# Feed-forward steps of the first and last tile issued beside other stages, in a three-sublayer block on eight cores

## What was changed

The first 14 steps a and b of tile 1's first feed-forward move from beside the first tile's items into the first tile's input projection (groups 21 to 34). The first 20 steps a and b of tile 6's second feed-forward move from beside the last tile's items into the last tile's input projection (from group 9), whose 12 gate groups (z) now come first, as in the other tiles, with the norm of tile 6 beside them. The last 9 steps o of that feed-forward are kept back and issued around the last norm, behind the output projection. The remaining feed-forward steps are spread over the 64 slots of the items. The squares for tile 6's final norm, that norm and its output steps move into the last feed-forward. The moved pairs take Silu in one ScalarE instruction instead of the three (Exp, Ln, Exp) used beside the items.

```diff
@@ -31,6 +31,11 @@
 NSLOTS = 64
 
 
+EARLY0 = 7
+EARLY7 = 10
+KEPT = 9
+
+
 class Sig:
 
 
@@ -50,9 +55,13 @@
     return [("o", t, f, dc, p) for dc in range(KC) for p in range(3)]
 
 
-def silu_by_exp(t, f):
-
-    return f == 0 or t == NT - 2
+def silu_by_exp(t, f, j):
+
+    if (t, f) == (1, 0):
+        return j >= EARLY0
+    if (t, f) == (NT - 2, 1):
+        return j >= EARLY7
+    return f == 0
 
 
 def z_steps(t, i):
@@ -75,18 +84,10 @@
 
 
 def in_proj_steps(t):
-    z = [z_steps(t, i) for i in range(3)]
-    if t < NT - 1:
-        gate = z[0] + z[1] + z[2]
-        for n in range(12):
-            gate[min(n + 2, 11)].append(("zs",) + gate[n][0][1:])
-        out = gate + conv_steps(t)
-    else:
-        for g in z:
-            for n in range(4):
-                g[n].append(("zs",) + g[n][0][1:])
-        c = conv_steps(t)
-        out = c[:12] + z[0] + c[12:16] + z[1] + c[16:20] + z[2] + c[20:]
+    gate = [g for i in range(3) for g in z_steps(t, i)]
+    for n in range(12):
+        gate[min(n + 2, 11)].append(("zs",) + gate[n][0][1:])
+    out = gate + conv_steps(t)
     out[-1] += [("cs", t, 19), ("xt", t, 3), ("xt", t, 7)]
     return out
 
@@ -145,16 +146,22 @@
                     L.append(("nh", 1, 0, n - 12))
                 if n in (29, 31, 33, 35):
                     L.append(dts[n // 2 - 14])
+                if 21 <= n < 21 + 2 * EARLY0:
+                    L.append(ffn_in_steps(1, 0)[n - 21])
         elif t == NT - 1:
             nhs = norm_apply(t - 1, 2)
+            early = ffn_in_steps(t - 1, 1)[:2 * EARLY7]
             for n, g in enumerate(groups):
-                L += g
+                if 0 <= n - HEAD < len(early):
+                    L.append(early[n - HEAD])
                 if n == 2:
-                    L.append(("nm", t - 1, 2))
-                if n >= 20 and n % 2 == 0:
-                    L.append(nhs[n // 2 - 10])
-                if n in (24, 26, 28, 30):
-                    L.append(dts[n // 2 - 12])
+                    L += g[:1] + [("nm", t - 1, 2)] + nhs[:2] + g[1:]
+                else:
+                    L += g
+                if 3 <= n < 9:
+                    L.append(nhs[n - 1])
+                if n in (22, 24, 26, 28):
+                    L.append(dts[n // 2 - 11])
         else:
             head = groups[:HEAD]
             nhs = norm_apply(t - 1, 2)
@@ -183,13 +190,21 @@
 
         ft, ff = (t + 1, 0) if t + 1 < NT else (t - 1, 1)
         ffn = ffn_in_steps(ft, ff) + ffn_out_steps(ft, ff)
+        kept = []
+        if t == 0:
+            ffn = ffn[2 * EARLY0:]
+        elif t == NT - 1:
+            kept = ffn[len(ffn) - KEPT:]
+            ffn = ffn[2 * EARLY7:len(ffn) - KEPT]
+
+        at = {max(k, k * NSLOTS // len(ffn)): s for k, s in enumerate(ffn)}
         ys = y_steps(t - 1) if 0 < t < NT - 1 else []
         for sl in range(max(NSLOTS, len(ffn))):
-            if sl < len(ffn):
-                s = ffn[sl]
+            if sl in at:
+                s = at[sl]
                 L.append(s)
-                if s[0] == "o" and s[4] == 2:
-                    L.append(("sq", ft, 1 if ff == 0 else 3, s[3]))
+                if s[0] == "o" and s[4] == 2 and t < NT - 1:
+                    L.append(("sq", ft, 1, s[3]))
             if t == 0 and sl % 3 == 1 and sl // 3 < 16:
                 L.append(("ada", 20 + sl // 3))
             if t == 0 and sl == 50:
@@ -200,8 +215,6 @@
                 L.append(("fs", t - 1))
             if ys and sl >= 9 and sl % 6 == 3 and (sl - 9) // 6 < 8:
                 L += ys[(sl - 9) // 6]
-        if t == NT - 1:
-            L.append(("fs", t - 1))
 
         nhs = norm_apply(t + 1, 1)
         for n, (dc, p) in enumerate([(dc, p) for dc in range(KC) for p in range(2)]):
@@ -214,12 +227,19 @@
             if p == 1:
                 L.append(("sq", t, 2, dc))
     t = NT - 1
-    L += [("nm", t, 2)] + norm_apply(t, 2)
+    L += kept[:3] + [("nm", t, 2)]
+    nhs = norm_apply(t, 2)
+    for n in range(max(8, KEPT - 3)):
+        L += kept[3 + n:4 + n] + nhs[n:n + 1]
     ys = y_steps(t - 1)
     for n, s in enumerate(ffn_in_steps(t, 1)):
         L.append(s)
-        if n % 5 == 4 and n // 5 < 8:
-            L += ys[n // 5]
+        if n < 8:
+            L.append(("sq", t - 1, 3, n))
+        if n == 9:
+            L.append(("fs", t - 1))
+        if n >= 12 and n % 3 == 2 and (n - 14) // 3 < 8:
+            L += ys[(n - 14) // 3]
     for s in ffn_out_steps(t, 1):
         L.append(s)
         if s[4] == 2:
...
@@ -1086,7 +1106,7 @@
                 _, t, f, j = s
                 e.wait_ge(p_a.sem, p_a[t, f, j])
                 th_free(e, s)
-                if silu_by_exp(t, f):
+                if silu_by_exp(t, f, j):
                     e.activation(out=th[:, j % 2, :], in_=bank(s), func=AF.Exp, scale=-1.0).then_inc(a_e.sem, 1)
                     e.wait_ge(a_e.sem, a_e[t, f, j])
...
```

More of the change, by code:

```diff
@@ L575, in build_program @@
         a_h = sig("a_h", K("nh"))
-        a_e = sig("a_e", K("a", lambda s: silu_by_exp(s[1], s[2])))
-        a_ln = sig("a_ln", K("a", lambda s: silu_by_exp(s[1], s[2])))
-        a_th = sig("a_th", [s[1:] for s in P.steps if s[0] == "b" and silu_by_exp(s[1], s[2]) or s[0] == "a" and not silu_by_exp(s[1], s[2])])
+        a_e = sig("a_e", K("a", lambda s: silu_by_exp(s[1], s[2], s[3])))
+        a_ln = sig("a_ln", K("a", lambda s: silu_by_exp(s[1], s[2], s[3])))
+        a_th = sig("a_th", [s[1:] for s in P.steps if s[0] == "b" and silu_by_exp(s[1], s[2], s[3]) or s[0] == "a" and not silu_by_exp(s[1], s[2], s[3])])
         a_nl = sig("a_nl", K("nm"))
@@ L610, in build_program @@
         v_h = sig("v_h", K("nh"))
-        v_w = sig("v_w", K("b", lambda s: silu_by_exp(s[1], s[2])))
+        v_w = sig("v_w", K("b", lambda s: silu_by_exp(s[1], s[2], s[3])))
         v_g = sig("v_g", K("b"))
@@ L821, in bank_free @@
                 k, a = prev[0], prev[1:]
-                if k == "a" and silu_by_exp(a[0], a[1]):
+                if k == "a" and silu_by_exp(*a):
                     e.wait_ge(v_w.sem, v_w[a])
```

## The computation

```python
D_MODEL, BATCH, SEQ, CHUNK = 1024, 8, 4096, 64
SSM_WIDTH, SSM_HEADS, SSM_GROUPS, SSM_STATE, POOL_WIDTH, D_FF = 1536, 24, 4, 128, 512, 2816

def swiglu(h, w_in, w_out):
    a, b = jnp.split(h @ w_in, 2, axis=-1)
    return (jax.nn.silu(a) * b) @ w_out

def hybrid_mixer(h, w_in, w_pool, pool_scale, conv_w, conv_b, dt_bias, a_log, d_skip, ssm_norm_g, w_out):
    proj = h @ w_in
    ...
    u_pool, z, xbc, dt_raw = jnp.split(proj, [i0, i1, i2], axis=-1)
    y_pool = pool_mixer(u_pool, w_pool, pool_scale)
    xbc = jax.nn.silu(causal_depthwise_conv(xbc, conv_w, conv_b))
    ...
    y = ssd_chunked(xs, dt, A, Bm, Cm) + d_skip.astype(jnp.float32)[:, None] * xs.astype(jnp.float32)
    y = y.reshape(b, s, SSM_WIDTH) * jax.nn.silu(z.astype(jnp.float32))
    ...
    return jnp.concatenate([y_pool, y_ssm], axis=-1) @ w_out

def reference(x, c, w_ada, b_ada, norm_g, ffn1_in, ffn1_out, w_in, ...):
    ...
        h = modulate(rmsnorm(x, norm_g[layer, 0]), shift[:, 0], scale[:, 0])
        x = x + FFN_RES_WEIGHT * gate[:, 0, None, :] * swiglu(h, ffn1_in[layer], ffn1_out[layer])
        h = modulate(rmsnorm(x, norm_g[layer, 1]), shift[:, 1], scale[:, 1])
        mix = hybrid_mixer(h, w_in[layer], ...)
        x = x + gate[:, 1, None, :] * mix
        h = modulate(rmsnorm(x, norm_g[layer, 2]), shift[:, 2], scale[:, 2])
        x = x + FFN_RES_WEIGHT * gate[:, 2, None, :] * swiglu(h, ffn2_in[layer], ffn2_out[layer])
    return rmsnorm(x, final_g)
```

## The kernel as it stood

| what | value |
|---|---|
| time, median of 3 runs | 3318.19 us (3315.97 to 3374.17) |
| profiled execution, its own time | 3308.74 us |
| its span, slowest core (3) | 3307.2 us |
| spans of the 8 cores | 3288.1 to 3307.2 us |
| PE busy | 2958.8 us (89%) |
| DVE, ACT, POOL busy | 54%, 46%, 42% |
| mean granted TensorE clock of the cores | 0.960 to 0.964 |

### One profiled run, no edit

How to read it: one execution, slowest core, us unless ns; L and a number is a source line. 1 busy time by engine, 2 the same in 40 slices (tenths; PEclk the granted TensorE clock), 3 DMA queues, 4 the chain that set the end, 5 groups by cost and what they waited for, 6 DMA issues and landing times.

```text
span 3307.2 us, 55845 instructions; the slowest of 8 cores (3288.1 to 3307.2 us)
## 1 busy us (share of the span) xinstructions
PE 2958.8 (89%) x14404; PEld 1352.5 (41%) x14404; DVE 1798.9 (54%) x2689; ACT 1525.1 (46%) x3167; POOL 1400.7 (42%) x1418
## 2 busy tenths in 40 slices
PE   2568588798899999999999999999999999979988
PEld 1223244343444444444444444444444444434433
DVE  3332778355593538535682638545672749467422
ACT  2222565243463536445563536445553546366421
POOL 2223467332583227622482228521681238427511
PEclk9788899899999999999999999999999999999999
DMA  9998787769754555445454645454454545434434
GB/s 267 294 309 255 237 221 228 248 198 299 227 141 148 179 160 150 144 167 163 135 145 137 195 157 138 155 168 154 140 151 143 183 148 143 156 118 127 125 112 137
DMA packets 387077, 587.49 MB, mean 178 GB/s; under 512 B 142194, under 2 KB 274006, under 8 KB 386774
## 3 DMA queue, kind: packets, MB, share of 16 engines
q1 hardware_dynamic: 376614, 566.77, 56.3%
q10 hardware_dynamic: 10160, 17.15, 1.8%
HBM read 489.45 MB, written 65.01 MB: 168 GB/s over the span
## 4 chain that ended last, share of the span: by engine, by line
PE 72%; DMA 9%; DVE 6%; issue 5%; ACT 4%; SPq 3%; POOL 1%; DVEq 0%; ACTq 0%; POOLq 0%
PE PS L891 39%; PE PS L917 15%; PE PS L1025 6%; PE PS L941 4%; DMA sb_xT<-ffn_in 4%; PE PS L983 3%; PE PS L978 2%; DVE sb_mix L1337 2%; DMA sb_xT<-w_ada 2%; DMA sb_xT<-ffn_out 1%; SPq L717 1%; SPq L727 1%; PE PS L1009 1%; PE PS L879 1%; DVE sb_th L1295 1%
## 5 line engine op out<-in xcount | busy, mean ns | idle before, releaser
L891 PE MATMUL PS<-sb_hTf,sb_ringF 128*128 128x512 bf16 x5632 | 1339.1, 386 | 126.5 <-DVE sb_th L1302 74.3
L891 PEld LDWEIGHTS PS<-sb_hTf,sb_ringF 128*128 128x128 bf16 x5632 | 550.0, 99 | 831.1 <-issue 245.7
L917 PE MATMUL PS<-sb_gT,sb_ringF 128*128 128x512 bf16 x2816 | 631.9, 382 | 14.1 <-DVE sb_ringF L1264 6.6
L1467 POOL TENSOR_TENSOR sb_acc<-sb_acc,sb_sqb 128x512 f32<-128x512 f32 x224 | 288.0, 1286 | 775.1 <-ACT sb_sqb L1076 765.8
L1337 DVE SCALAR_TENSOR_TENSOR sb_mix<-sb_mix,sb_vecs 128x512 f32<-128x512 f32 x480 | 399.7, 837 | 147.7 <-ACT sb_mix L1144 113.6
L1306 DVE TENSOR_TENSOR sb_gT<-sb_th,PS 128x512 bf16<-128x512 f32 x352 | 241.7, 687 | 349.9 <-PE PS L891 310.2
L917 PEld LDWEIGHTS PS<-sb_gT,sb_ringF 128*128 128x128 bf16 x2816 | 274.6, 98 | 351.4 <-issue 40.5
L891 PE MATMUL PS<-sb_mix,sb_ringM 128*128 128x512 bf16 x1536 | 365.5, 384 | 28.4 <-DVE sb_ringM L1264 17.7
L1076 ACT ACTIVATE sb_sqb<-sb_xT 128x512 f32<-128x512 f32 x224 | 137.9, 624 | 384.8 <-DVE sb_xT L1316 310.9
L1316 DVE SCALAR_TENSOR_TENSOR sb_xT<-PS,sb_gatec,sb_xT 128x512 f32<-128x512 f32 x128 | 95.6, 749 | 329.1 <-PE PS L917 329.0
L891 PEld LDWEIGHTS PS<-sb_mix,sb_ringM 128*128 128x128 bf16 x1536 | 151.0, 99 | 217.0 <-issue 43.0
(11 more groups left out here) (130 smaller groups left out, 3698.8 us busy)
## 6 DMA issues: line engine op xcount, KB each, us to landing
sb_ringF<-scr_a SPq DMA_DIRECT2D x154, 512.0 KB, 4.4
sb_ringF<-scr_b SPq DMA_DIRECT2D x154, 512.0 KB, 4.0
sb_ringF<-scr_o SPq DMA_DIRECT2D x112, 512.0 KB, 4.3
sb_ringM<-scr_cv SPq DMA_DIRECT2D x70, 512.0 KB, 4.4
sb_xT<-ffn_in SPq DMA_DIRECT2D x58, 512.0 KB, 10.3
sb_ringM<-scr_mo SPq DMA_DIRECT2D x56, 512.0 KB, 3.7
sb_xT<-w_ada SPq DMA_DIRECT2D x42, 512.0 KB, 7.3
sb_ringF<-scr_o SPq DMA_DIRECT2D x56, 384.0 KB, 3.4
```

The source lines that it names most:

```text
L891: mm = e.matmul(bank(s), lhsT=wview(r, u)[:, kc, q * 128:(q + 1) * 128], rhs=h[:, kc, :], start=(kc == 0), stop=(kc == 7))
L917: mm = e.matmul(bank(first), lhsT=wview("F", u)[:, kk, (dc % 2) * 128:(dc % 2 + 1) * 128], rhs=gT[:, k, :], start=(k == 0), stop=(k == NJ ...
L1467: e.tensor_tensor(out=acc[:], in0=acc[:], in1=sqb[:, P.sq_n[t, n, kc] % 2, :], op=ALU.add).then_inc(g_acc.sem, 1)
```

## On the chip

Change in run time: -0.25%.

The changed kernel took 3309.12 us in the median; its ratio to the kernel before is 0.9975 with a 95% interval of 0.9965 to 0.9985. Some runs on both sides were disturbed and stand in the medians but not in the ratio; 0.9975 of some 3316 us is a gain of 8 us, where 28 us were forecast.

A forecast was written before the change was run, and what follows sets the result against it. TensorE was taken to bound the kernel where both halves of a tile are woven, with holes elsewhere. Last tile -18 us and first tile -10 us gave about -28 us: 3290 us, between 3266 and 3314.

The forecast's parts named there:

- the last tile's 18 us: Last tile: -30 + 12 + 4 = -14 us, and some -4 for tile 6's final norm taken out of the way.
- The items: Last tile's items: GpSimd's chain can't go far below 98 us plus filling and draining; 145 becomes about 115, -30 us.
- 4 us lost ahead of the output projection: Last tile, ahead of the output projection: a loss of 4 us, set against the items' -30 us.
- 4 us won by taking tile 6's final norm out: Last tile: final norm of tile 6 taken out of the way, some -4 us.
- The last projection: Last tile's input projection: 20 moved steps cost 38 us of TensorE, mostly absorbed; the stage grows by 12 us.
- 22 us of idle time plus a fuller clock take most of: Last input projection: TensorE's 22 us idle and a clock above 0.89 absorb most of the moved steps' 38 us.
- The last norm: Last tile's norm: kept steps fill TensorE's hole, idle 8 of 14 us; its length stays about 14 us.
- The first tile: First tile: of 26 us moved out of the items, 16 credited and 6 lost in the projection, -10 us.
- VectorE's load: First tile's projection: VectorE is busy 18.86 of 20 us, so 6 us are lost there.

## Looking back

### Why the prediction was wrong

The forecast was a gain of 28 us, 18 in the last tile and 10 in the first; measured were 8 us, 1.7 in the last tile and 5.6 in the first (0.5 between them). The 3309 us lie inside the stated 3266 to 3314 us, but by the width of that range: of the last tile's 18 us hardly any came.

The main cause: in the last tile the moved steps did not fill TensorE's holes, they moved them. TensorE's idle time in the last tile's projection (mean of the cores) fell only from 22.0 to 14.2 us, and in the items it rose from 7.9 to 20.4 us, where TensorE now waits for GpSimd. The projection grew by 24.2 us (98.2 to 122.4 us) and the stretch behind the items by 4.4 us, against 30.2 us won in the items. With the new order of the gate groups kept and none of the 29 steps moved, the last tile took 416.2 us, against 417.2 us with all of them moved and 418.9 us before: the moves themselves brought nothing there. With the first tile's part alone the kernel measured 0.9982 of before, with everything 0.9975.

Point by point:

- **The items, forecast right.** The prediction said that the stretch of 145 us beside the items would lose 30 us and no more, because GpSimd's chain can't go far below 98 us; 4 us lost ahead of the output projection and 4 us won by taking tile 6's final norm out were to cancel. It lost 30.2 us (151.0 to 120.8 us from the first item to the output projection), though 29 steps, some 50 us of TensorE, had left it. Taking the squares and the norm out alone, without any of the steps, had brought 5.7 us of that (151.0 to 145.3 us); the 4 us lost were not measured by themselves. TensorE waited for GpSimd's mask product 12 times, 14.4 us in all, while GpSimd was busy 93 of 100 us and, but for its start and end, waited for nobody. Leaving out most of two of GpSimd's six operations there brought the items to 105.9 us, so GpSimd's rate was the bound. Its work came to 104 us and not to 98: the squares did leave (99 us without the other moves), but the item's operations took longer. The Trainium skill (GPSIMD Engine Reference, 3.1 Elementwise — side-by-side cycle accounting) has a two-input addition take 1.96 times as long on GpSimd as on VectorE; the trace agrees, with 1038 ns against 546 ns, 1.9 times, for adding 384 columns in these items (VectorE's reads PSUM).

- **The last projection, mis-sized by half: +24.2 us instead of +12.** The step that failed is "22 us of idle time plus a fuller clock take most of" the 38 us of early steps. The price was near (the 20 steps start 1.73 us apart, 34.6 us in all, where the prediction had 38), but idle time took only 7.8 us of it and the clock, up from 0.90 to 0.95 in this stretch, some 3 us. The forecast counted the idle time of the whole stretch and never asked where in the list it lies. The kernel before had these waits on TensorE there (core 3):

```profile
PE PS L891 <- ACT sb_hTf L1082: 9.4, 2, 7.3
PE PS L962 <- DVE sb_dtc L1361: 9.1, 1, 9.1
```

  The first is the wait of the woven feed-forward's own first step for tile 6's norm, at the end of the stretch; the early steps need the same norm, so they could not have filled it. The second stands in the middle, for VectorE's dt work. Moving the gate groups and the norm to the front took the first away and put others in its place: with that order and no early steps TensorE waited 4.2 us at the head, for ScalarE in the norm's steps, 7.3 us behind the convolution, for the first item's start on VectorE, and 4.1 and 3.3 us in between. After the change the two in between are gone, and 4.2 and 7.1 us are still there. TensorE works through its list in order, so a step fills only a wait that stands next to it. Of the order the Trainium skill (TensorE: Matmul & The Clock Gate, Step-by-step: what each phase is for) says: "The MATMULs themselves stay in program order"; the trace agrees, early steps and groups alternate on TensorE exactly as listed, each 1.73 us. Of the 20 early steps, six stand ahead of the first convolution group, beside gate and up groups that follow one another on TensorE with hardly a gap; they delay the convolution by their whole 10 us (its first step on VectorE at 45.1 us instead of 34.8). The other 14 make TensorE the slowest engine where they stand (71 of 71 us), and behind the last of them, with seven convolution groups and the first item's start left alone, TensorE idles for 10 of 29 us.

- **This was shown by three runs.** With the gate groups leading and no early steps, the projection took 101.4 us: the new order costs 3 us, so the early steps cost 21. With the same 20 steps beside the groups from the third convolution group to the last, it took 112.1 us, and the kernel 0.994 of before: the steps then cost 11 us, half as much, for no other reason than their place. With the gate groups put back between the convolution groups it took 129.3 us, since the early steps then waited 17.3 us for the norm's products behind the convolution. A first theory, that the leading gate groups cost the time by delaying the convolution, fell with the first of these runs: the convolution started 28 us later and the stretch grew by 3.

- **The last norm, forecast as free, cost 4.3 us at the end.** The prediction had the hole of 14 us keep its length. With the 9 kept steps the stretch behind the output projection is 146.3 us, without them 142.0 us: they take 14.6 us of TensorE where there were 8 us before the next feed-forward could begin, so that it begins later. They save 3.0 us in the items, because GpSimd bounds those. On balance, keeping them back cost about 1 us. The kept steps (L937) and the first matmuls of the last feed-forward (L911), by the timeline of TensorE after (start and length in us; the norm's own matmul is left out):

```profile
3157.17 4.91 PE L937 MATMUL PS<-sb_gT,sb_ringF 128*128 128x512 bf16 x22
...
3162.78 9.66 PE L937 MATMUL PS<-sb_gT,sb_ringF 128*128 128x512 bf16 x44
3172.28 1.24 PE L911 MATMUL PS<-sb_hTf,sb_ringF 128*128 128x512 bf16 x5
...
3176.59 15.93 PE L911 MATMUL PS<-sb_hTf,sb_ringF 128*128 128x512 bf16 x73 [0.63 <-ACT sb_hTf L1102]
```

  The feed-forward's first matmul comes 15 us after the output projection's end (3157.2 us), and its even pace 19 us after; in the kernel before the first came after 8 us and the even pace after 13. TensorE's time is not all of it: VectorE adds each kept output to x between the norm's products, in order, and these additions wait for TensorE, so the norm itself ends later (its last product on ScalarE 19 us after the output projection, 14 before), and TensorE waits for it behind the kept steps (core 1, 3157 to 3185 us):

```profile
DVE sb_xT L1336 <- PE PS L937: 7.5, 3, 4.0
PE PS L911 <- ACT sb_hTf L1102: 2.3, 3, 1.4
```

- **The first tile, right in kind and somewhat too large: -5.6 us instead of -10.** As forecast, the projection grew by 6 us (134.7 to 140.9); that VectorE's load was the reason, as the prediction has it, was not tried. The items lost 9.3 us and the stretch behind them 2.5, where 16 were credited: with 21 us of TensorE's work gone, the first tile's items had TensorE busy for 130 of 162 us, VectorE for 132 and GpSimd for 131 of them, so no engine was left clearly in the lead. Which of the three sets them was not tried.

### What to carry to other kernels

Idle time of an in-order engine can be filled only by work that stands in the list where the wait stands: before moving work into a stage, find the waits in the timeline and put the work next to them, one piece per piece of the slow chain and none ahead of that chain's start. Work taken out of a stage gains only down to the next engine's busy time (here some 104 us of GpSimd), so what lies beyond that is better left where it is. When a stage's gain and its neighbour's loss nearly cancel, cut all traces at the same steps: the two of 24 and 30 us were plain there, while the kernel's time showed 0.25%.

### What the runs showed of the hardware

GpSimd's operations have a large fixed part: with 24 instead of 384 columns, the sum fell from 1038 to 368 ns and the product with the gate from 1148 to 306 ns (16 instructions each), a sixteenth of the columns for about a third of the time.

```profile
L1557 POOL TENSOR_TENSOR sb_mix<-sb_mix 128x24 f32<-128x24 f32 x16 | 5.9, 368 | 3.8 <-DVE sb_mix L1445 3.8
L1567 POOL TENSOR_TENSOR sb_mix<-sb_mix,sb_sz 128x24 f32<-128x24 f32 x16 | 4.9, 306 | 0.1
```

One operation's mean also moves from kernel to kernel, with the same operands: GpSimd's first mask product took 1117 ns in the last tile's items before and 1380 ns after; VectorE's product of 128x384 (L1420 after) took 831 ns before, 1163 ns after and 597 ns with GpSimd's two operations lightened. What beside them makes the difference was not tried.
